# A hybrid S5 + HGRN2 + PEER decoder layer: the S5 input matrices move from GpSimd to VectorE, and TensorE's work around them is reordered

### Which function is being tuned?

```python
proj = x @ w_in                      # 1024 x 4608: [s5 u | q | f | i (v) | g | gate_a | gate_b]
y_a = s5_branch(u)                   # 32 groups x 16 channels, 64 complex states in each group
y_b = hgrn2_branch(q, f, i, g)       # 4 heads of 128, chunkwise
merged = sigmoid(gate_a) * (y_a @ w_pa) + sigmoid(gate_b) * (y_b @ w_pb)
x = layer_norm(ALPHA * x + merged @ w_o)
x = layer_norm(ALPHA * x + peer(x))  # 8 heads x top 16 of 16384 experts for each token

def s5_branch(u):
    lam_bar = exp(lam * dt)
    b_bar = ((lam_bar - 1.0) / lam)[..., None] * b_mat
    bu = einsum('bsgh,gph->sbgp', u, b_bar)
    states = associative_scan(lambda l, r: (r.a * l.a, r.a * l.b + r.b), (lam_bar, bu))
    y = real(einsum('sbgp,ghp->bsgh', states, c_mat)) + d_skip * u
    y = gelu(y)
    return y * sigmoid(y @ w_glu + b_glu)
```

### What was edited?

VectorE makes `Wnat` itself, directly behind the powers, with the same three operations for each of the four parts; then the scan's powers `cp`; then `Wout`. GpSimd is left with the low parts up to unit 15. TensorE's order becomes: units 0 to 10, two turns, unit 11, two turns, the first v pair (units 12 and 13), four turns, the chunk states (each part waits only for its own turned matrices), the second v pair into banks 6 and 7, the scan's first turn, the kernels, and no further unit at level 0, then one unit at each later level as before. The number of units ahead of the S5 output stays 21; behind it there are three instead of two, so that one unit fewer is left for the place after the HGRN2 levels. ScalarE follows the same order; it takes the v units behind the chunk states, and copies the high parts of units 14 and 15 together. The DMAs that fill `Toe` are issued by SP, after the load of unit 19, instead of by GpSimd.

```diff
--- before.py
+++ after.py
@@ -31,7 +31,7 @@
 
 
 
-FILL_SCAN, FILL_Y, FILL_LEVEL, GLU_AT, LATE = (2, 1, 1, 1, 1, 1), 2, (2, 1, 1, 1, 1, 1, 1, 0), 1, 3
+FILL_SCAN, FILL_Y, FILL_LEVEL, GLU_AT, LATE = (0, 1, 1, 1, 1, 1), 3, (2, 1, 1, 1, 1, 1, 1, 0), 1, 3
 NBUF = 10
 OUT_ORDER = ((0, 0), (0, 1), (1, 0), (2, 0), (3, 0), (1, 1), (2, 1), (3, 1))
 OUT_BANK = (4, 5, 6, 7, 4, 5, 6, 7)
@@ -53,7 +53,8 @@
 PI = 3.1415925
 
 RING = 4
-TURN_AT = 10
+TURN_AT = 11
+TOE_AT = 19
 AHEAD = 3
 
 U_S5, U_F, U_Q, U_V, U_G, U_GA, U_GB, U_END = 0, 4, 8, 12, 16, 20, 28, 36
@@ -64,7 +65,12 @@
 
 def unit_scan(lv):
 
-    return U_V + 2 + sum(FILL_SCAN[:lv])
+    return U_G + sum(FILL_SCAN[:lv])
+
+
+def unit_bank(m):
+
+    return 6 + m % 2 if U_V + 2 <= m < U_G else m % 2
 
 
 def slot_free_after(m):
@@ -233,7 +239,6 @@
         xT_loaded = [sem(f"xT_loaded{i}") for i in range(4)]
         zu_stored = sem("zu_stored")
         zy_stored = sem("zy_stored")
-        powers_ready = sem("powers_ready")
         gated_a = sem("gated_a")
         w_in_loaded = [sem(f"w_in_loaded{i}") for i in range(RING)]
         x_high_ready = sem("x_high_ready")
@@ -249,7 +254,6 @@
         angles_ready = sem("angles_ready")
         trig_ready = sem("trig_ready")
         in_matrices = sem("in_matrices")
-        in_products = sem("in_products")
         in_turned = sem("in_turned")
         in_taken = sem("in_taken")
         out_matrices = sem("out_matrices")
@@ -355,6 +359,13 @@
             sp.dma_start(masks_in, level_masks).then_inc(constants_loaded, 16)
             for m in range(3, U_END):
                 load_unit(m)
+                if m == TOE_AT:
+                    sp.wait_ge(toeplitz_zeroed, 1)
+                    sp.wait_ge(kernels_taken, 8)
+                    for tau in range(L):
+                        n = GH * (L - tau)
+                        sp.dma_start(Toe[GH * tau:GH * tau + GH, :, GH * tau:P], Ksb[0:GH, :, 0:n]
+                                     ).then_inc(toeplitz_placed, 16)
                 if m == unit_scan(SCAN) + 2:
 
                     sp.wait_ge(scan_step, 4 * SCAN)
@@ -424,31 +435,7 @@
             pool.wait_ge(masks_ready, 1)
             for tau in range(L):
                 pool.dma_start(Uc[GH * tau:GH * tau + GH], by_step(zU, tau)).then_inc(chunks_loaded, 16)
-            split_low(U_Q + 1)
-
-            pool.wait_ge(powers_ready, 1)
-            for q in range(4):
-                gs = slice(8 * q, 8 * q + 8)
-                if q >= 2:
-                    pool.wait_ge(in_turned, 2 * (q - 1))
-                full = [P, 8, L, GH]
-                bb = BB[:, gs, :].unsqueeze(2).to_broadcast(full)
-                bbs = BBs[:, gs, :].unsqueeze(2).to_broadcast(full)
-                pool.tensor_tensor(Wnat[q % 2], bb, rpr[:, gs].unsqueeze(3).to_broadcast(full), ALU.mult
-                                   ).then_inc(in_products, 1)
-                pool.tensor_tensor(wsum, bbs, rpi[:, gs].unsqueeze(3).to_broadcast(full), ALU.mult
-                                   ).then_inc(in_products, 1)
-                pool.wait_ge(in_products, 2 * q + 2)
-                pool.tensor_tensor(Wnat[q % 2], Wnat[q % 2], wsum, ALU.add).then_inc(in_matrices, 1)
-                split_low(U_Q + 2 if q == 0 else U_V)
-                pool.wait_ge(in_matrices, q + 1)
-            split_low(U_V + AHEAD)
-
-            pool.wait_ge(toeplitz_zeroed, 1)
-            pool.wait_ge(kernels_taken, 8)
-            for tau in range(L):
-                n = GH * (L - tau)
-                pool.dma_start(Toe[GH * tau:GH * tau + GH, :, GH * tau:P], Ksb[0:GH, :, 0:n]).then_inc(toeplitz_placed, 16)
+            split_low(U_G)
 
             for lv in range(SCAN):
                 w = 1 << lv
@@ -526,7 +513,7 @@
             def unit(m):
 
                 act.wait_ge(unit_computed, m + 1)
-                bank = PS[:, m % 2]
+                bank = PS[:, unit_bank(m)]
                 if m < U_F:
                     act.activation(uT[:, m], bank.rearrange("p (c t) -> p t c", t=L), ACT.Copy).then_inc(unit_taken, 1)
                 elif m < U_Q:
@@ -552,37 +539,43 @@
                         act.wait_ge(mixer_a_ready, CH)
                     act.activation(sgb[:, m - U_GB], bank, ACT.Sigmoid).then_inc(unit_taken, 1)
 
-                m += AHEAD
-                if m < U_END:
-                    act.wait_ge(w_in_loaded[m % RING], 16 * (m // RING + 1))
-                    act.activation(w_hi[:, m % RING], w_in_s[:, m % RING], ACT.Copy).then_inc(w_high_ready, 1)
+                for ahead in {U_V - 1: (m + AHEAD, m + AHEAD + 1), U_V: ()}.get(m, (m + AHEAD,)):
+                    if ahead < U_END:
+                        act.wait_ge(w_in_loaded[ahead % RING], 16 * (ahead // RING + 1))
+                        act.activation(w_hi[:, ahead % RING], w_in_s[:, ahead % RING], ACT.Copy
+                                       ).then_inc(w_high_ready, 1)
+
+            def turned(qs):
+                for q in qs:
+                    act.wait_ge(in_turned, q + 1)
+                    act.activation(WinT[:, 4 * q:4 * q + 4, :], PS[:, 2 + q % 2].rearrange("p (a b) -> p a b", a=4),
+                                   ACT.Copy).then_inc(in_taken, 1)
 
             for m in range(U_S5, TURN_AT):
                 unit(m)
-
-            for q in range(8):
-                if q == 4:
-                    for m in range(TURN_AT, U_V):
-                        unit(m)
-                act.wait_ge(in_turned, q + 1)
-                act.activation(WinT[:, 4 * q:4 * q + 4, :], PS[:, 2 + q % 2].rearrange("p (a b) -> p a b", a=4),
-                               ACT.Copy).then_inc(in_taken, 1)
+            turned((0, 1))
+            for m in range(TURN_AT, U_V):
+                unit(m)
+            turned((2, 3))
+            turned((4, 5, 6, 7))
+            for j in range(4):
+                act.wait_ge(chunk_states, j + 1)
+                act.activation(S[:, 8 * j:8 * j + 8, :], PS[:, 4 + j].rearrange("p (a b) -> p a b", a=8),
+                               ACT.Copy).then_inc(states_taken, 1)
+            for m in range(U_V, U_G):
+                unit(m)
             for q in range(8):
                 act.wait_ge(kernels_computed, q + 1)
                 act.activation(Ksb[0:GH, 4 * q:4 * q + 4, :],
                                PS[0:GH, 2 + q % 2].rearrange("p (a b) -> p a b", a=4), ACT.Copy).then_inc(kernels_taken, 1)
 
-            for j in range(4):
-                act.wait_ge(chunk_states, j + 1)
-                act.activation(S[:, 8 * j:8 * j + 8, :], PS[:, 4 + j].rearrange("p (a b) -> p a b", a=8),
-                               ACT.Copy).then_inc(states_taken, 1)
-            fill = list(range(U_V, U_END))
+            fill = list(range(U_G, U_END))
 
             def fill_in(n):
                 for _ in range(n):
                     unit(fill.pop(0))
 
-            fill_in(2 + sum(FILL_SCAN))
+            fill_in(sum(FILL_SCAN))
             for j in range(4):
                 act.wait_ge(s5_computed, j + 1)
                 act.activation(Yc[:, 8 * j:8 * j + 8, :], PS[:, 4 + j].rearrange("p (a b) -> p a b", a=8),
@@ -699,7 +692,9 @@
                 pair = U_V <= m < U_G
                 first = m - (m - U_V) % 2 if pair else m
                 pe.wait_ge(w_low_ready, first + 2 if pair else m + 1)
-                if m >= 2:
+                if U_V + 2 <= m < U_G:
+                    pe.wait_ge(states_taken, 4)
+                elif m >= 2:
                     pe.wait_ge(unit_taken, m - 1)
                 if pair:
                     s = first % RING
@@ -709,7 +704,7 @@
                         for k in range(KD):
                             xl, xh = x_lo[k // 2], x_hi[k // 2]
                             for n, (a, b) in enumerate(((xh, wl), (xl, wh), (xh, wh))):
-                                last = pe.matmul(PS[:, m % 2, 2 * P * (t % 2):2 * P * (t % 2 + 1)],
+                                last = pe.matmul(PS[:, unit_bank(m), 2 * P * (t % 2):2 * P * (t % 2 + 1)],
                                                  a[:, k % 2, ts], b[:, k],
                                                  start=k == 0 and n == 0, stop=k == KD - 1 and n == 2)
                 else:
@@ -723,55 +718,67 @@
                                              start=k == 0 and n == 0, stop=k == KD - 1 and n == 2)
                 last.then_inc(unit_computed, 1)
 
+            def turn(qs):
+                for q in qs:
+                    pe.wait_ge(in_matrices, q // 2 + 1)
+                    if q >= 2:
+                        pe.wait_ge(in_taken, q - 1)
+                    for a in range(4):
+                        last = pe.transpose(PS[:, 2 + q % 2, a * P:(a + 1) * P],
+                                            Wnat[q // 2 % 2][:, 4 * (q % 2) + a].rearrange("p l h -> p (l h)"), ident)
+                    last.then_inc(in_turned, 1)
+
             for m in range(U_S5, TURN_AT):
                 unit(m)
-
             pe.wait_ge(constants_loaded, 16 * N_CST)
```

(80 more changed lines are left out.)

### What did one profiled run look like?

One profiled execution on the slowest core, in us unless ns is written; L12 is line 12 of the kernel. 1 busy time (PEld: TensorE's weight loads), 2 busy tenths in 40 slices (PEclk: granted clock), 3 DMA queues, 4 the chain that ended last, 5 costly groups with the idle time before them and its releaser, 6 DMA issues.

```text
span 1786.2 us, 15387 instructions
## 1 busy us (share of the span) xinstructions
PE 1543.3 (86%) x4664; PEld 770.9 (43%) x4664; DVE 1202.3 (67%) x2605; ACT 727.7 (41%) x1881; POOL 732.7 (41%) x620
## 2 busy tenths in 40 slices
PE   6889989999998888888888887979898887979786
PEld 4677767767443333323233332323233332323222
DVE  7978656453658766667676666766666777666664
ACT  2331345320145544444444444544444444444443
POOL 4876421200154444444444444434444444444441
PEclk9999989999999999999999999999999999999999
DMA  7632322146499999999999999999999999999994
GB/s 192 109 51 71 80 86 83 36 165 259 165 388 421 421 421 421 422 421 422 422 421 421 421 422 420 422 422 421 421 419 421 422 414 421 407 423 422 421 422 204
DMA packets 123619, 591.24 MB, mean 331 GB/s; under 512 B 11264, under 2 KB 48304, under 8 KB 56832
## 3 DMA queue, kind: packets, MB, share of 16 engines
q0 software_dynamic: 75488, 542.28, 74.4%
q1 hardware_dynamic: 46224, 46.87, 8.1%
q10 hardware_dynamic: 1824, 1.11, 0.3%
HBM read 584.85 MB, written 4.19 MB: 330 GB/s over the span
## 4 chain that ended last, share of the span: by engine, by line
DMA 41%; PE 35%; DVE 13%; ACT 5%; POOL 3%; issue 3%; SPq 0%; DVEq 0%; POOLq 0%
DMA arena<-in_peer_uv,idxU 40%; PE PS L964 16%; DVE arena L1026 5%; DVE arena L1415 4%; PE PS L934 4%; PE PS L722 3%; PE PS L909 3%; PE PS L897 2%; PE PS L840 1%; PE PS L712 1%; ACT arena L666 1%; DMA w_in_s<-in_w_in 1%; PE PS L820 1%; PE PS L801 1%; ACT arena L662 1%
## 5 line engine op out<-in xcount | busy, mean ns | idle before, releaser
L964 PE MATMUL PS<-arena 128*128 128x512 f32 x2048 | 986.4, 616 | 188.6 <-ACT arena L666 186.8
L483 POOL DMA_INDIRECT arena<-in_peer_uv,idxU x512 | 562.4, 1098 | 846.7 <-PE PS L964 681.0
L1415 DVE CUSTOM_DVE_ANT_0 arena<-arena 128x1024 f32<-128x1024 f32 x512 | 626.3, 1224 | 404.7 <-DMA arena<-in_peer_uv,idxU 404.5
L964 PEld LDWEIGHTS PS<-arena 128*128 128x128 f32 x2048 | 367.1, 192 | 773.0 <-ACT arena L666 438.7
L660 ACT ACTIVATE arena<-acts 128x1 f32<-128x1 f32 x512 | 103.5, 202 | 649.3 <-DVE acts L1415 648.4
L1026 DVE TENSOR_TENSOR arena<-arena 128x512 f32<-128x512 f32 (+12 forms) x215 | 203.6, 960 | 37.5 <-ACT arena L598 32.7
L666 ACT ACTIVATE arena<-sq,arena 128x128 f32<-128x128 f32 x512 | 205.5, 401 | 16.7
L662 ACT ACTIVATE arena<-arena,gates 128x1 f32<-128x1 f32 x512 | 150.8, 295 | 16.6
L411 POOL TENSOR_TENSOR w_lo<-w_in_s,w_hi 128x1024 fp32r<-128x1024 f32 x33 | 84.3, 2557 | 111.4 <-ACT w_hi L558 111.2
L722 PE MATMUL PS<-x_hi,w_lo 128*128 128x512 f32 x256 | 107.9, 422 | 22.4 <-DVE x_lo L1026 11.4
L934 PE MATMUL PS<-arena 128*128 128x512 f32 x256 | 119.9, 592 | 0.4 <-DMA arena<-in_w_pq 0.4
(11 more groups left out here) (185 smaller groups left out, 1169.1 us busy)
## 6 DMA issues: line engine op xcount, KB each, us to landing
w_in_s<-in_w_in SPq DMA_DIRECT2D x36, 512.0 KB, 3.7
arena<-in_w_pq SPq DMA_DIRECT2D x8, 1024.0 KB, 16.0
arena<-in_peer_uv,idxU POOLq DMA_INDIRECT x512, 20.0
arena<-in_w_o SPq DMA_DIRECT2D x2, 2048.0 KB, 15.6
arena<-in_xT SPq DMA_DIRECT2D x4, 512.0 KB, 9.0
arena<-in_w_pa SPq DMA_DIRECT2D x1, 2048.0 KB, 8.5
arena<-in_w_pb SPq DMA_DIRECT2D x1, 2048.0 KB, 8.1
arena<-in_x SPq DMA_DIRECT2D x4, 512.0 KB, 5.0
```

Of the source, the lines that this page charges most:

```text
L483: pool.indirect_dma_start(uv[b].rearrange("p a d -> p (a d)"), None, peer_uv, bass.IndirectOffsetOnAxis(idxU[n % 2][:, k:k + 1], 0)).then_ ...
L964: last = pe.matmul(PS[:, 4 + 2 * (tile % 2) + e], diag[:, m % NDIAG], uv[m % NBUF][:, 1, 512 * e:512 * e + 512], start=head == 0 and k == ...
L1415: dve.tensor_tensor_reduce(uv[m % NBUF][:, 0], uv[m % NBUF][:, 0], x1[:, n // HEADS], 1.0, 0.0, ALU.mult, ALU.add, acts[n % 2][:, k:k + 1] ...
```

### How fast was the old version?

| what | value |
|---|---|
| time, median of 3 runs | 1786.81 us (1786.77 to 1788.16) |
| the profiled execution's own time | 1787.99 us |
| its span | 1786.2 us |
| its mean granted TensorE clock | 0.977 |
| TensorE matmul busy | 1543.3 us (86%) |
| VectorE busy | 1202.3 us (67%) |
| ScalarE busy | 727.7 us (41%) |
| GpSimd busy | 732.7 us (41%) |

### What was expected?

TensorE was taken to bound the kernel's first stage, with holes up to the scan caused by GpSimd. An earlier level 1 (15.7 us) plus a third unit (4.3) made 20 us: 1767 us predicted, range 1757 to 1778.

### Did it help?

Faster: a run takes 0.54% less time than it did.

The changed kernel took 1778.36 us, the median of 4 runs (1774.45 to 1779.37), against 1786.79 us before. The ratio is 0.9946, with a 95% interval from 0.9933 to 0.9958: faster by 0.54%. The medians are 8.4 us apart and the two profiled spans 9.5 us, where 20 us were forecast. The profiled execution's span is 1776.7 us (1786.2 before), its own time 1778.49 us.

The account below looks back on a forecast made before the run.

Parts of the forecast that it names:

- the first term: Up to the scan: level 1 starts near 136 where it started at 151.7, 15.7 us earlier.
- The second: Behind the S5 output: a third unit fills most of TensorE's idle time; counted in the sum as 4.3 us.
- first turn at 123: Scan start: TensorE's own work at full clock, added from about 70 us, puts the scan's first turn near 123.
- low part of unit 9: Ahead of the scan: ready at about 70 us with the change, where it ended at 75.5.
- the third unit: Behind the S5 output, TensorE nearly idle from 225 to 233 at low clock: filling most of that gives 3 to 6 us.
- `Wout` would be done in time for the v units: VectorE ahead of the scan: all its matrices finished by about 118 us, in time for the v units.
- 1.3 us for one of its operations: VectorE's output matrices: an uncontended operation estimated at 1.3 us.
- the kernels are held up: Behind the scan's first turn: kernels take 8.3 us, held up some 4 us because ScalarE first waits for unit 18's load.
- Levels 1 to 5: In the scan: these levels keep their pace.
- The way to the slower side named in the forecast: VectorE's matrices come so late that v units, scan and kernels slip by 20 us; about 1792 us, chance of slower 0.03.
- the rest of the kernel is moved forward whole: Rest of the kernel: moved forward whole, since its matmuls and gathers have no fixed start.

### Why the prediction had the right direction and twice the size

The forecast was 1767 us, 20 us below the kernel before, in two terms: 15.7 us because level 1 of the scan starts earlier, and 4.3 us from a third projection unit behind the S5 output. Measured were 1778.36 us against 1786.79, and 9.5 us between the two profiled spans. Level 1 started 11.9 us earlier (139.7 against 151.5) and the S5 output, behind all levels, 12.9 us earlier; with that the first term measured 12.9 us. The second measured about -3 us, together 9.9. Both terms failed in size, the second in sign as well.

The main cause of the gain is that TensorE no longer waits for GpSimd on the way to the scan: between 60 and 150 us these waits fell from 12.4 us to 0.4. The first turn of the scan starts at 123.8 us instead of 136.7, and the S5 output at 187.4 instead of 200.3. Part of it is the clock, which the forecast took in only by adding up at full clock: from 60 us to the S5 output TensorE's idle time fell by about 9.6 us, and its busy time by 3.3 us, as the granted clock rose from 0.94 to 0.99. The forecast had the first turn at 123, by adding TensorE's own work at full clock behind the low part of unit 9, and that time held within 1 us, with some luck: the low part was ready at 72.1 and not at 70, and the work behind it was shorter than the sum. The early first turn needs both parts of the change. With TensorE's new order alone, and the input matrices still on GpSimd, TensorE waited 14.0 us for GpSimd, the first turn came at 144.7 and the time was 1.0024 of before (0.24% slower). With the matrices on VectorE alone, in the old order, TensorE waited 13.4 us for `Wout`, the first turn came at 135.7 and the time was 0.9991 of before, no clear difference. With either part alone, GpSimd or `Wout` stood in front of the scan; together the two parts took both away.

The step that failed most is the third unit. It was to fill a hole of TensorE behind the S5 output and keep its clock up, for 3 to 6 us. The hole shrank from 7.4 to 4.2 us, but the HGRN2 level behind it still ran at a granted clock of 0.51 (6.9 us, 7.1 before; 6.2 to 7.1 over the five profiles with three units), so little or nothing came back from the clock. The unit's weights have a low part to be made, and GpSimd made it while VectorE prepared the first HGRN2 level: VectorE's six operations there took 9.11 us instead of 6.91, and they end that wait. At the other end nothing was saved: the unit that is no longer run behind the HGRN2 levels had filled time in which TensorE had nothing else. TensorE is now idle there for 6.2 us, up to 331, where it was idle for 0.8 with two units, and its turns behind that hole took 421 ns each instead of 273. From the S5 output to the second output projection the profiles with three units took 198.9 us in the mean of five, those with two 196.0 in the mean of three; 2.3 us of that lie ahead of the first HGRN2 level and were the same in every profile, the other 0.6 are within the scatter. With two units put back the changed kernel took 1773.63 us, 0.9932 of before.

The first term lost 2.8 us, and here the step that failed is that `Wout` would be done in time for the v units: it ended at 124.9 us and not at about 118. The forecast put down 1.3 us for one of its operations, and the eight that ran undisturbed took about 1.35; but four collided with GpSimd's products for the scan and took 2.1, so that the twelve took 19.27 us, and they started at 105.6, after 14.4 us in which VectorE waited for the turns to free its buffers and six collided operations of the input matrices (13.7 us, where the six before the wait took 7.3 in this profile). ScalarE may take the v units only behind `Wout`; it took them all between 125.0 and 129.0, TensorE's second pair of turns waited 3.4 us for that, and the three low parts released in one burst, 7.9 us of GpSimd, collided with VectorE in level 0 of the scan. When six operations of `Wout` were put into VectorE's wait, `Wout` ended at 117.9, the first turn stayed at 122.4, and the S5 output followed 58.5 us behind it instead of 63.6: 1771.22 us against 1774.94 for the change on the same chip. So `Wout`'s lateness cost 5.1 us. That the term lost only 2.8 is luck: two wrong steps of the sum nearly cancelled. It counted some 4 us in which the kernels are held up while ScalarE waits for the load of unit 18; in the changed kernel there was no such wait, and where ScalarE did wait 3.3 us for that load, with half of `Wout` moved, TensorE lost 0.3 us by it. And it left out level 0's own eight turns, 3.5 us. With `Wout` in time level 1 started 11.1 us behind the first turn, where the forecast had 13; with `Wout` late it was 15.8. Levels 1 to 5, which were to keep their pace, were 1.0 us faster.

The way to the slower side named in the forecast, VectorE's matrices so late that everything slips, did not occur in the change, but a small step leads to it. With the scan powers, too, put into VectorE's wait beside the half of `Wout`, the last input matrices came 2.0 and 2.6 us late for their turns, the granted clock fell to 0.50 and the chunk states took 13.6 us instead of 7.3; the time was 1783.97 us, and almost the whole gain was gone.

That the rest of the kernel is moved forward whole held: from the first matmul of the second output projection on, all eight profiles took 1388.1 to 1389.4 us. On the collisions, the page "SBUF — State Buffer" of the Trainium skill says, in "SBUF: two separate sides", that VectorE (with two SBUF inputs, against a GpSimd operation that reads SBUF) and GpSimd take a shared pair of ports as an exclusive lock for a whole instruction, whichever starts first. The traces agree: a VectorE operation of 32 elements in each partition that takes 0.19 us took 2.27 us when it started 0.2 us behind a GpSimd subtraction of 2.43 us. By that rule of the Trainium skill one more GpSimd subtraction beside VectorE costs a stretch that VectorE bounds up to its length, which gives the sign of the third unit's effect: the added subtraction took 3.0 us, and the stretch became 2.2 us longer.

### What carries over to other kernels?

Before filling a hole of one engine with work, look at what feeds that work: here the unit went to an idle TensorE, but its low part went to GpSimd in the one stretch in which VectorE, which it holds up, ended the wait. When work moves to another engine, ask what that engine made before and who waits for it first; the new place of `Wout` needed TensorE's new order, and neither part alone made the kernel measurably faster. A producer that waits for its buffers is a place for other work, as long as the product that is needed next stays first: six operations of `Wout` in VectorE's wait brought 3.7 us in the median, while the same six with the 32 short ones of the scan powers cost about 6.

### What did the runs show of the hardware?

Where the scan powers stood in VectorE's wait, two short holes of TensorE, 2.04 and 2.56 us with 1.1 us of work between, were followed by a granted clock of 0.50 for the next 13.6 us of uninterrupted work, and 0.57 for the 6.9 us behind that; the 13.6 us alone lost more (6.3 us) than the holes themselves. In the changed kernel a single hole of 4.2 us was followed by 6.6 us at 0.51, and one of 7.4 us before the change by 7.1 us at 0.50: shortening this hole did not bring its clock back. The hole of 3.4 us ahead of the S5 kernels was followed by 2.3 us at 0.79 and 8.3 us at 0.85 in one profile of the changed kernel, and by 3.3 us at 0.50 and 8.3 us at 0.86 in the other, so the same hole in the same program did not cost the same clock. And a very short VectorE operation beside GpSimd is the dearest one in proportion: 2.27 us for one of 0.19.
